# A gather ring whose slots are given out by expected release, with a selection tile to each slot

**Profile.** How to read it: one execution, slowest core, us unless ns; L and a number is a source line. 1 busy time by engine, 2 the same in 40 slices (tenths; PEclk the granted TensorE clock), 3 DMA queues, 4 the chain that set the end, 5 groups by cost and what they waited for, 6 DMA issues and landing times.

```text
span 3142.8 us, 28657 instructions
## 1 busy us (share of the span) xinstructions
PE 2536.7 (81%) x8934; PEld 1103.3 (35%) x8934; DVE 2124.1 (68%) x4655; ACT 805.7 (26%) x1823; POOL 2170.2 (69%) x2227
## 2 busy tenths in 40 slices
PE   6998783779878988898889878887898778744598
PEld 4776442533333233323332333333233333211122
DVE  4447758997876686767778677867776877666500
ACT  2235830212222222132222221222122212200122
POOL 6994004667777777777777777777777777777775
PEclk9999895879989998899989998999899989867799
DMA  8333115999999999999999999999999999999998
GB/s 304 97 101 134 60 54 215 369 403 414 417 419 419 419 411 419 418 407 419 418 419 398 419 419 419 417 411 416 418 412 419 419 412 419 409 420 417 419 419 352
DMA packets 327583, 1144.92 MB, mean 364 GB/s; under 512 B 46213, under 2 KB 49797, under 8 KB 325256
## 3 DMA queue, kind: packets, MB, share of 16 engines
q0 software_dynamic: 299520, 1090.65, 86.1%
q1 hardware_dynamic: 27914, 52.44, 4.7%
HBM read 1134.57 MB, written 8.39 MB: 364 GB/s over the span
## 4 chain that ended last, share of the span: by engine, by line
PE 39%; DMA 23%; POOL 15%; DVE 13%; issue 6%; ACT 3%; SPq 0%; DVEq 0%; ACTq 0%; POOLq 0%
PE psum L1770 22%; DMA arena<-in_v,arena 15%; POOL arena L530 15%; DVE arena L1331 8%; DMA arena<-in_u,idx_u 8%; PE psum L1703 4%; PE psum L1519 4%; PE psum L1657 2%; PE psum L1497 2%; PE psum L1645 1%; PE psum L1606 1%; PE psum L1500 1%; PE psum L1471 1%; DMA wbig<-in_w_mod 1%; DVE arena L1067 1%
## 5 line engine op out<-in xcount | busy, mean ns | idle before, releaser
L1770 PE MATMUL psum<-arena 128*32 128x512 f32 x4096 | 1328.5, 673 | 283.3 <-DMA arena<-in_v,arena 275.0
L1331 DVE CUSTOM_DVE_ANT_0 arena<-arena,psum 128x1024 f32<-128x1024 f32 x1024 | 1228.3, 1219 | 440.1 <-DMA arena<-in_u,idx_u 426.8
L530 POOL DMA_INDIRECT arena<-in_u,idx_u x1024 | 971.2, 948 | 435.1 <-issue 230.1
L530 POOL DMA_INDIRECT arena<-in_v,arena x1024 | 972.2, 949 | 325.5 <-issue 257.8
L1770 PEld LDWEIGHTS psum<-arena 128*32 128x32 f32 x4096 | 381.1, 118 | 1168.7 <-issue 1020.8
L821 ACT ACTIVATE arena<-arena 128x32 f32<-128x32 f32 x1024 | 315.0, 319 | 1318.0 <-PE psum L1770 1316.4
L1703 PE MATMUL psum<-wbig,arena 128*128 128x512 f32 x512 | 231.6, 607 | 1.1 <-ACT arena L783 1.1
L1606 PE MATMUL psum<-kT,arena 64*128 64x512 f32 (+1 forms) x384 | 172.1, 586 | 32.5 <-ACT arena L733 32.0
L1638 PE MATMUL psum<-arena,v 128*64 128x128 f32 x1120 | 143.1, 286 | 22.7 <-ACT arena L744 22.7
L1626 PE MATMUL psum<-ident,arena 128*128 128x128 f32 x560 | 104.5, 310 | 67.6 <-DVE arena L1174 34.1
L744 ACT ACTIVATE arena<-psum 128x512 f32<-128x512 f32 x168 | 87.8, 526 | 231.0 <-PE psum L1626 230.8
(11 more groups left out here) (241 smaller groups left out, 2164.9 us busy)
## 6 DMA issues: line engine op xcount, KB each, us to landing
arena<-in_w_mod POOLq DMA_DIRECT2D x32, 512.0 KB, 4.2
arena<-in_u,idx_u POOLq DMA_INDIRECT x1024, 8.0
arena<-in_v,arena POOLq DMA_INDIRECT x1024, 8.6
wbig<-in_wq SPq DMA_DIRECT2D x1, 7168.0 KB, 21.5
arena<-in_xin SPq DMA_DIRECT2D x5, 1024.0 KB, 5.8
arena<-in_w_mod SPq DMA_DIRECT2D x2, 2048.0 KB, 10.6
wbig<-in_w_mod SPq DMA_DIRECT2D x2, 2048.0 KB, 20.4
arena<-in_xin SPq DMA_DIRECT2D x8, 512.0 KB
```

The source lines that it names most:

```text
L530: pool.indirect_dma_start(ring[:, r, :], None, t[table], bass.IndirectOffsetOnAxis(idx[:, j:j + 1], 0)).then_inc(got[r], 16)
L1331: V.tensor_tensor_reduce(ring[:, r, :], ring[:, r, :], hx_cur, 1.0, 0.0, ALU.mult, ALU.add, act_[:, j:j + 1]).then_inc(S["u_used"], 1)
L1770: ins = M(bank(4 + b)[QP * q:QP * q + QP, :], lhsT=sel[:, j % SELS, :], rhs=ring[:, r, 512 * b:512 * b + 512], start=(i == 0), stop=(i == ...
```

**Starting point.**

| what | us |
|---|---|
| median of 3 runs | 3144.68 |
| lowest, highest | 3143.21, 3145.85 |
| profiled execution's own time | 3144.64 |
| its span in the profile | 3142.8 |
| TensorE matmuls busy | 2536.7 (81%) |
| VectorE busy | 2124.1 (68%) |
| GpSimd busy | 2170.2 (69%) |
| packets of the gathers, share of 16 DMA engines | 86.1% |

**Task.**

```python
def one(xc):                                   # 128 tokens, 8 heads, 16 experts a head
    q = (xc @ wq).reshape(PEER_CHUNK, PEER_HEADS, 2, PEER_DKEY // 2)
    s = jnp.einsum('nhpd,hpkd->nhpk', q, subkeys).astype(jnp.float32)
    s1, i1 = lax.top_k(s[:, :, 0], PEER_TOPK)
    s2, i2 = lax.top_k(s[:, :, 1], PEER_TOPK)
    ...
    top_s, pos = lax.top_k(cand_s, PEER_TOPK)
    idx = jnp.take_along_axis(cand_i, pos, axis=-1)
    g = jax.nn.softmax(top_s, axis=-1).astype(xc.dtype)
    act = jax.nn.gelu(jnp.einsum('nhkd,nd->nhk', u[idx], xc))
    return jnp.einsum('nhk,nhkd->nd', g * act, v[idx])
```

**Modification.** A slot was the gather's place in the order modulo eleven, so that each gather waited for the one eleven places earlier. Now the kernel, while it is built, goes through the same order and gives each gather the slot that it expects back first: a slot with U counts as held for 8 places, one with V for 14. The wait is then for whatever held that slot, and the reader's wait counts the uses of the slot. The order of the gathers is the same. The selection tiles, which ScalarE may make ahead of TensorE, are eleven in place of eight.

```diff
@@ -56,16 +56,15 @@
 HALF_SLOTS = SLOTS // 2
 RING = 11
 QUADS, QP = 4, 32
-SELS = 8
+SELS = 11
 EPS = 1e-6
 NEG = -3.0e38
 GELU_C, GELU_K = 0.044715, 0.7978845608028654
 ATT_T = 3 * NQ
 
-STRIDE = 2 * SLOTS
+HELD_U, HELD_V = 8, 14
 LEAD, TAIL = 60, 4
 RUN = 4
-MIXED = 3 * (SLOTS - TAIL - LEAD)
 
 G2_AT, TURN = 30, 56
 HEAD_EVERY, FIRST_T = 4, 3
@@ -132,7 +131,7 @@
         lam = sb("lam", [P, 2, LF])
         lt = sb("lt", [P, 5, 2 * LF])
         lruk = sb("lruk", [P, 2 * LF])
-        ARENA = 30200
+        ARENA = 30328
         arena = sb("arena", [P, ARENA])
 
         at = [0]
@@ -269,29 +268,43 @@
 
             return bank(2 * u + i // 4)[:, (i % 4) * NK:(i % 4 + 1) * NK]
 
-        def u_place(c, j):
-
-            if isinstance(c, int) and c == 0:
-                return j
-            return SLOTS + LEAD + 3 * RUN * (j // (2 * RUN)) + j % (2 * RUN) - STRIDE
-
-        def v_place(c, j):
-
-            if j < LEAD or isinstance(c, int) and c == NX - 1:
-                return SLOTS + j
-            if j < SLOTS - TAIL:
-                return SLOTS + LEAD + 3 * RUN * ((j - LEAD) // RUN) + 2 * RUN + (j - LEAD) % RUN
-            return SLOTS + LEAD + MIXED + j - (SLOTS - TAIL)
-
-        def landed(eng, c, place):
-
-            r = slot(c, place)
-            eng.wait_ge(got[r], 16 * ((c * STRIDE + place) // RING + 1))
+        def gather_order():
+
+            for j in range(SLOTS):
+                yield "u", 0, j
+            for j in range(LEAD):
+                yield "v", 0, j
+            for c in range(NX - 1):
+                for b in range(0, SLOTS - TAIL - LEAD, RUN):
+                    for j in range(2 * b, 2 * b + 2 * RUN):
+                        yield "u", c + 1, j
+                    for j in range(LEAD + b, LEAD + b + RUN):
+                        yield "v", c, j
+                for j in range(SLOTS - TAIL, SLOTS):
+                    yield "v", c, j
+                for j in range(LEAD):
+                    yield "v", c + 1, j
+            for j in range(LEAD, SLOTS):
+                yield "v", NX - 1, j
+
+        def share_slots():
+
+            free_at, uses, holder, at_ = [0] * RING, [0] * RING, [None] * RING, {}
+            for place, (table, c, j) in enumerate(gather_order()):
+                r = min(range(RING), key=lambda i: (free_at[i], i))
+                uses[r] += 1
+                at_[table, c, j] = r, uses[r], holder[r]
+                holder[r] = "%s_used" % table, c * SLOTS + j + 1
+                free_at[r] = place + (HELD_U if table == "u" else HELD_V)
+            return at_
+
+        shares = share_slots()
+
+        def landed(eng, table, c, j):
+
+            r, uses, _ = shares[table, c, j]
+            eng.wait_ge(got[r], 16 * uses)
             return r
-
-        def slot(c, place):
-
-            return (c * STRIDE + place) % RING
 
         q_scr = nc.dram_tensor("q_scr", (NX, P, 4 * P), F32, kind="Internal").ap()
         l_scr = nc.dram_tensor("l_scr", (LF, P, SEQ), F32, kind="Internal").ap()
@@ -535,63 +548,27 @@
                 if j % HALF_SLOTS == 0:
                     pool.wait_ge(S["idx_ready"], 2 * c + j // HALF_SLOTS + 1)
                     pool.sem_inc(S["u_opened"], 1)
-                freed(c, u_place(c, j))
-                gather("u", idx_u, j, slot(c, u_place(c, j)))
+                gather("u", idx_u, j, freed("u", c, j))
 
             def v_gather(c, j):
 
                 if j == 0:
                     pool.wait_ge(S["idxT_copied"], c + 1)
                     pool.sem_inc(S["v_opened"], 1)
-                freed(c, v_place(c, j))
-                gather("v", idx_v[c % 2], token(j), slot(c, v_place(c, j)))
-
-            def freed(c, place):
-
-                place -= RING
-                first, last = isinstance(c, int) and c == 0, isinstance(c, int) and c == NX - 1
-                if first and place < SLOTS:
-                    if place >= 0:
-                        pool.wait_ge(S["u_used"], place + 1)
-                    return
-                if place < SLOTS:
-                    c, place = c - 1, place + STRIDE
-                    last = False
-                n = place - SLOTS - LEAD
-                if n < 0 or last:
-                    pool.wait_ge(S["v_used"], c * SLOTS + LEAD + n + 1)
-                elif n >= MIXED:
-                    pool.wait_ge(S["v_used"], c * SLOTS + SLOTS - TAIL + n - MIXED + 1)
-                elif n % (3 * RUN) >= 2 * RUN:
-                    j = LEAD + RUN * (n // (3 * RUN)) + n % (3 * RUN) - 2 * RUN
-                    pool.wait_ge(S["v_used"], c * SLOTS + j + 1)
+                gather("v", idx_v[c % 2], token(j), freed("v", c, j))
+
+            def freed(table, c, j):
+
+                r, _, holder = shares[table, c, j]
+                if holder is not None:
+                    pool.wait_ge(S[holder[0]], holder[1])
+                return r
+
+            for table, c, j in gather_order():
+                if table == "u":
+                    u_gather(c, j)
                 else:
-                    j = 2 * RUN * (n // (3 * RUN)) + n % (3 * RUN)
-                    pool.wait_ge(S["u_used"], c * SLOTS + (SLOTS + j + 1))
-
-            def mixed_gathers(c):
-
-                for b in range(0, SLOTS - TAIL - LEAD, RUN):
-                    for j in range(2 * b, 2 * b + 2 * RUN):
-                        u_gather(c + 1, j)
-                    for j in range(LEAD + b, LEAD + b + RUN):
-                        v_gather(c, j)
-                for j in range(SLOTS - TAIL, SLOTS):
                     v_gather(c, j)
-
-            def lead_gathers(c):
-
-                for j in range(LEAD):
-                    v_gather(c, j)
-
-            for j in range(SLOTS):
-                u_gather(0, j)
-            lead_gathers(0)
-            for c in range(NX - 1):
-                mixed_gathers(c)
-                lead_gathers(c + 1)
-            for j in range(LEAD, SLOTS):
-                v_gather(NX - 1, j)
 
 
         @block.scalar
@@ -1327,7 +1304,7 @@
             def u_slots(c, lo, hi):
 
                 for j in range(lo, hi):
-                    r = landed(dve, c, u_place(c, j))
+                    r = landed(dve, "u", c, j)
                     V.tensor_tensor_reduce(ring[:, r, :], ring[:, r, :], hx_cur, 1.0, 0.0, ALU.mult, ALU.add,
                                            act_[:, j:j + 1]).then_inc(S["u_used"], 1)
 
@@ -1765,7 +1742,7 @@
                 for j in range(lo, hi):
                     q, i = j % QUADS, j // QUADS
                     pe.wait_ge(S["sel_ready"], c * SLOTS + j + 1)
-                    r = landed(pe, c, v_place(c, j))
+                    r = landed(pe, "v", c, j)
                     for b in range(2):
                         ins = M(bank(4 + b)[QP * q:QP * q + QP, :], lhsT=sel[:, j % SELS, :],
                                 rhs=ring[:, r, 512 * b:512 * b + 512], start=(i == 0), stop=(i == QP - 1))
```

**Estimate beforehand.** Gather transfers (1.25 us each at 420 GB/s) and GpSimd (1.24 us) were taken to run at nearly the same pace. Wins of 4 us and 2 us, about 5 us in all, gave 3140 us, 8 in 10 between 3124 and 3150.

**Outcome.** Change in run time: +0.5%.

The kernel became slower: 3162.63 us (3157.86 to 3165.31) against 3145.26 us (3141.79 to 3152.37), ratio 1.005 with a 95% interval of 1.0039 to 1.0061. The profiled execution took 3155.09 us, a little less than the timed ones, so the differences between the two profiles, 10.5 us of span, are somewhat smaller than the 17 us between the medians.

A forecast was written before the change was run, and what follows sets the result against it.

The forecast's parts named there:

- the rival: U slots wanted back after 8 places: VectorE held 2 us by attention work stops the issue; 12 us lost, 3157 us, chance 0.14.
- the waits that could go: GpSimd's waits beyond 0.30 us, 1100 to 2700 us: 24 us behind TensorE, 5 behind VectorE; 13 us could go, a third won.
- the strongest way to a slower end: U slot wanted after 10 us, landing and product 8.3 + 1.2 us; a held VectorE loses 12 us, 3157 us; slower 0.14.
- The waits in the leads: Where all eleven slots hold V rows: five waits of some 3.3 us, 16 us, stay because the oldest slot is still taken.
- Its two gains, 4 and 2 us: 4 us won from GpSimd's waits between 1100 and 2700 us, and 2 us for the stretches outside: about 5 us in all.
- its 419 GB/s for the mixed streams: Transfer rate where the streams are mixed, given as the sign that already issued gathers hide most of the other 13 us.
- the queue of issued gathers: Gathers already issued, some seven of eleven slots in flight, hide most of the other 13 us of GpSimd's waits.
- the rate leaves little to win: Gather transfers: by the rate alone, all that is left is 5/420 of 2,400 us, 29 us.

**Why the prediction was wrong.**

The prediction gave 3140 us, 5 us less than before, with 3124 to 3150 as its range; the kernel takes 3162.63 us against 3145.26, ratio 1.005 (1.0039 to 1.0061).

**The main cause.** The new rule gives U slots out again before they can be free. It counts a U slot as held for 8 places of 1.24 us, but in the changed kernel U slots go to another gather after 6 places at the start of each mixed stretch (5 in the first), 223 times after 7 and 198 times after 8. A slot filled at 1739.66 us was given back at 1750.28 us, 8.6 places later, though VectorE had stood idle for 3.67 us waiting for that very row. GpSimd issues in order, so it stands still: its waits behind VectorE beyond the usual 0.30 us grew from 45.5 to 82.2 us. Outside the first pass, which is the same in both, slots taken 5 or 6 places back hold 24.3 us of this excess, those 7 places back 10.3 and those 8 places back 7.5, where the kernel before has 5.9 in all. With the ring rule alone, the tiles left at eight, the kernel took 3160.35 us, ratio 1.0042; with the tiles alone 3145.74 us, ratio 0.9998; with the same rule and U counted as held for 10 places and V for 12, so that no U slot came back before nine places, 3148.17 us, ratio 1.0.

**The step that failed: the gain was sized, and the loss was left to the rival.** The prediction counted the waits that could go, 13 us outside the leads, and won a third of them; the early reuse of U slots stood in its sum at nothing. It put that down as the strongest way to a slower end, 12 us and 3157 us at a chance of 0.14, because 8 places are 10 us, landing and product take 9.5, and VectorE might be held up for 2 us by other work. That was the right kind of wait with the wrong places and mostly the wrong condition. At the seven long halts VectorE was idle until the row landed. The wait as the prediction had it, for a slot 8 places back whose row had lain for 2.3 to 2.9 us while VectorE did other work, is in the trace six times, 0.8 to 1.9 us long, 7.2 us beyond the 0.30; so it is partly luck that the 12 us come near the 17 us measured. The prediction took the number 8 from the constant and did not go through the rule. The rule counts the V slots of the lead as held for 14 places, but there are only eleven slots, and in the lead they come round after eleven. So when the U gathers begin, the slots that would really come back next look later than the slot of the first U gather, and the seventh U gather takes that one, six places back. With the lead's slots counted as held for eleven places these halts were gone and the kernel took 3151.58 us, ratio 1.0015 (1.0005 to 1.0025): the start of the mixed stretches makes about two thirds of the loss, or more, since that run brought 10.1 us of new waits for V slots only nine places back. The rest goes with the reuse after 7 and 8 places inside the stretches, since it is gone when no U slot comes back before nine.

**The waits in the leads were said to stay, and went.** The prediction put 16 us there, as five waits of some 3.3 us. That was misread: between 1100 and 2700 us GpSimd has three waits of over 1 us in the leads before, and the leads hold 8 of the 28 us of excess, so that 20 us and not 13 lay outside.

```profile
1346.22 0.94 POOL L530 DMA_INDIRECT arena<-in_v,arena  x1 [2.17 <-PE psum L1770]
```

```profile
1711.67 1.64 POOL L530 DMA_INDIRECT arena<-in_v,arena  x1 [3.34 <-PE psum L1770]
```

```profile
2328.55 0.94 POOL L530 DMA_INDIRECT arena<-in_v,arena  x1 [1.80 <-PE psum L1770]
```

(Its two gains, 4 and 2 us, also make 6 and not 5, and its 419 GB/s for the mixed streams is not among the rows it names; the trace has it from 1745 to 1970 us. Neither slip bears on the outcome.) It was right that the slots of the lead are taken in the same round order. But over the whole span the excess behind TensorE in the leads fell from 12.4 to 3.1 us all the same. In a piece of the lead before (1680 to 1712 us) and after (1690 to 1735 us) the trace gives the time from issue to landing:

```profile
DMA to landing us min/median/max: 9.5/10.4/10.5
```

```profile
DMA to landing us min/median/max: 6.8/7.3/9.3
```

There each gather lands 3 us sooner, and TensorE gives its slots back in time; over all leads the median landing fell from 8.6 to 7.3 us. That the shorter landing is what removes these waits is argued, but the halts put into the kernel before agree with it: with the shorter ones the landing in the leads stayed at 8.6 us and their excess at 11.8, with the longer ones it was 8.1 us and the excess 3.7. The tiles have no part in it: with the tiles alone the excess behind TensorE was 32.9 us, with the ring alone 3.4 us.

The Trainium skill, page "DMA: Bandwidth & Descriptors", section "Anatomy of one DMA", gives about 2.0 us plus the bytes over 436 GB/s for one transfer issued by GpSimd, 3.2 us for 0.52 MB by its figure, an estimate. The traces agree as far as they reach: landing is counted here from the start of the issue, with its 0.94 us that is 4.1 us, and the shortest landing of the kernel before was 4.2 us. The median of before, 8.3 us, is about twice that, so by this estimate about half of it is waiting in the queue.

**What the queue hides.** The prediction let the queue of issued gathers hide most of a wait. Halts put into the kernel before at the same place show how far that holds: seven of 4.4 us, 28.8 us in all, cost 6.7 us (3153.43 against 3146.72 us), and seven of 8.3 us, 56.5 us in all, cost 28.1 us. What is given back comes out of later waits, mostly those behind TensorE (32.8 us before, 14.5 and 6.3 us with the halts). In the changed kernel the new waits behind VectorE came to 36.7 us and the given-back ones behind TensorE to 29.4 us; with 4.0 us more busy time of GpSimd that is 11.3 us, and the profiled span grew by 10.5. So the 29.4 us that the change seems to win behind TensorE are not shown to be a gain of holding V slots longer: plain halts of 28.8 us in all bring 18.3 of them, and the longer ones 26.5.

**What was right.** The tiles were given no part in the sum, and have none. Where the loss of the early reuse is taken out, the same rule ends at 3148.17 us, no faster than before. That the rate leaves little to win is not shown by this, since the waits behind TensorE, 31.3 us, are back there too.

**What to carry to other kernels.**

When slots of a ring are given out by an expected release, go through the rule once, list how many places back each reuse lies, and compare the shortest with the measured time from issue to release; the constant in the code is not that distance, above all where one phase passes into another. An in-order issuer that is as fast as the transfers and no faster has nothing to catch up with, so a wait that disappears from one releaser is a gain only if the total of the excess over all releasers falls. A halt of known length put in at the disputed place tells how much of it later waits give back.

**What the runs showed of the hardware.**

A queue of gathers hides only part of a halt of its issuer. In the changed kernel GpSimd stood still for 3.75 us up to 1750.56 us and for 1.42 us more up to 1755.42 us, 4.6 us beyond the usual 0.30. The 20 us from 1750 us ran at 364 GB/s in place of 420, which is worth 2.7 us (an estimate from these two rates). In stretches of 5 us the rate was 393 from 1750, 332 and 329 from 1755 and 1760, and 401 GB/s from 1765. It fell most from 1755 us on, when the last gather issued ahead of the halt (1745.87 us, 9.4 us to landing) had landed; those issued behind the halt landed within some 6 us. Why no more of the halt was hidden, with several gathers still under way, was not settled.
